# Attention with the values stationary, conv shifts by DMA, score pairs over both groups, and a sixth weight slot

## The chip, the cores and the metric

The kernel runs on the 8 cores of one Trainium2 chip, the same program on each, with no traffic between cores. Each core computes 96 rows of the output: 64 frames of the prompt (one chunk of eight) and 32 rows for the sample request, which only core 0 fills with data. The metric is device microseconds of the slowest core. Engines: TensorE (PE; its weight loads are PEld), VectorE (DVE), ScalarE (ACT), GpSimd (POOL) and SyncE (SP), which issues DMAs. ScalarE issues a few DMAs too (ACTq in the rows). On-chip tiles lie in SBUF; `bank[:, b]` is one of the eight PSUM banks, each 512 floats wide on 128 partitions.

## The reference, cut to what matters

One layer of an encoder: macaron FFN, a token mixer (attention beside a gated short convolution), a second FFN, and a per-layer embedding (PLE).

```python
r = x + 0.5 * rms_norm(swiglu_ffn(rms_norm(x, norm_ffn1_pre), w_ffn1_gate_up, w_ffn1_down), norm_ffn1_post)
z = rms_norm(r, norm_mix_pre) @ w_in            # q | k | v | b | c | xv
# attention: 8 heads of 64, head g*4+j uses k, v of group g (2 groups); own chunk and 2 before, plus the cache
scores = einsum('bcqkgd,bcskd->bckgqs', qc, kb) * ATTN_SCALE      # masked
m = maximum(max(scores), s); e = exp(scores - m)
probs = e / (sum(e) + exp(s - m))                # s: learned sink logit of the head
out = einsum('bckgqs,bcskd->bcqkgd', probs, vb)
# conv: causal, three taps
cin = c_gate * xv
conv = padded[:, 0:t] * w[0] + padded[:, 1:t+1] * w[1] + padded[:, 2:t+2] * w[2]   # two rows before, from a cache
mixed = concatenate([rms_norm(attn_out), rms_norm(b_gate * conv)]) @ w_out
r = r + rms_norm(mixed)
r = r + 0.5 * rms_norm(swiglu_ffn(rms_norm(r), w_ffn2_gate_up, w_ffn2_down))
r = r + rms_norm(sigmoid(rms_norm(r) @ w_ple_gate) * (p @ w_ple_proj))
```

D_MODEL is 1024, D_FF 2816, everything float32.

## The kernel before

**Weights.** All weights are one stream of 84 chunks of 128 x 2048 floats (1 MB), in order of use: 22 for the first FFN's up and gate, 11 for its down, then MIX = 33: k and v (33), q (34, 35), and the conv's c (36, 37), xv (38, 39) and b (40, 41) columns; OUT = 42 to 45 is w_out; FFN2 = 46 to 78; then PROJ and GATE. SyncE loads chunk c into a raw slot: five slots in turn (RAW = 5), and from chunk 50 on three more, which lie over tiles of finished stages (raw5 over xs, raw6 and raw7 over the tiles of the mixer). It waits until VectorE is done with the chunk that was there before (lo_made); chunk 50 waits for the last use of xs, chunk 51 for m_scaled 2 (both halves of the mixer's output scaled) and for the store of cin. One small load goes out behind each of chunks 5 to 12 (LATE): identity, conv weights, sinks, mask, shift matrices, caches, p.

**Splits.** Each product is done in three parts. ScalarE copies the chunk to `whi` in a rounded form (line 347, 1.9 us), VectorE subtracts it to get `wlo` (line 602, 2.3 us), each with four slots. A slot is free when TensorE has used the chunk four before (chunk_used). `rows()` multiplies hi by hi, lo by hi and hi by lo (lines 933 to 935); I call that a triple. `split_half` does half a chunk (lines 355 and 612).

**Order.** Every engine runs a list written out by hand; nothing overtakes within an engine. Waits are on semaphores. In the mixer, with the lines of the profile:

- TensorE: columns of q, turns of q, columns of c, scores of pairs 0 to 2 (line 1053; pair p is heads 2p and 2p+1 in the order g, j; a head of group 0 uses partitions 0 to 63 of qT and kall, one of group 1 64 to 127), columns of xv, scores of pair 3, turns of v, columns of b; then the two shift products (line 1076): a 98 x 96 matrix of ones and zeros times cin (96 rows and two from the cache) gives the rows shifted by one and by two. Then turn_probs(h) (three turns, line 910) and weigh(h) (three products with v, line 1096; the turned probabilities are stationary, 64 columns of v move), heads 0 to 7. Ahead of the last head stand four warm-up products (line 941, `stay_warm`) and the turns of the conv half (turn_mixed(0)). Then w_out: chunks 42 and 43 for the conv half, 44 and 45 for the attention half, with turn_mixed(1) after the first triple of chunk 43.
- ScalarE: exps of a pair (line 464), copies of v to SBUF (475, 476), split(OUT), exps(3), the sinks' exps, the load of the root table, split(OUT+1), copies of the turned probabilities of even heads (489) with split(OUT+2) and split(OUT+3) between; the store of cin (495); then for the conv half and the attention half: square (498), root (500), four rounded operands (505).
- VectorE: soften(pair) (mask, max; 704 to 712), cin (722), soften(3), split(OUT), denominators (727, 729), the two conv products with the shifted rows, out of PSUM (756, 758), copies of odd heads (734), split(OUT+1), adds (763, 766), the conv product (770), half splits of chunks 44 and 45 around mixed(0) and mixed(1) (reciprocal and scale, 740 and 742), mixed_low (750), the attention product with 1/denominator (779), split(FFN2), then the post-norm: sum, gain (792), split(FFN2+1), second gain, root, residuals (815).
- GpSimd: the conv product with the unshifted rows (line 335).

Of the kernel before, what the change touches and what calls it, by code (L numbers as in the profile page):

```python
# [29 lines left out]
F32 = mybir.dt.float32  # L30
F32R = mybir.dt.float32r
# [45 lines left out]
RAW, SPLIT = 5, 4  # L77
# [22 lines left out]
def encoder_layer(nc):  # L100
# [17 lines left out]
    shift_d = inp("shift", NB + 2, 2, NB)  # L118
# [7 lines left out]
    with ctx:  # L126
# [6 lines left out]
        def places(*groups):  # L133
# [19 lines left out]
        mask, shift = sb("mask_sb", [NB, NK]), sb("shift_sb", [NB + 2, 2, NB])  # L153
# [6 lines left out]
        (xs,), (raw5,) = places([("xs", [P, KD, 2, N1], F32R)], [("raw5", [P, W], F32)])  # L160
# [12 lines left out]
        (hs,), (s_sb, pT, c_sb, cin, t_a, t_b, m_nat), (hs2, raw6, raw7) = places(  # L173
            [("hs", [P, KF, 2, N1], F32R)],
            [("s_sb", [NB, NH, NK], F32), ("pT_turned", [P, NH, 3, NB], F32)]
            + [("c_sb", [NB, DA], F32), ("cin_sb", [NB + 2, DA], F32), ("t_a", [NB, DA], F32), ("t_b", [NB, DA], F32)] + [("m_nat", [NB, 2, DA], F32)],
            [("hs2", [P, KF, 2, NB], F32R), ("raw6", [P, W], F32), ("raw7", [P, W], F32)])
# [24 lines left out]
        g_nat_in, conv_cache_in, pre_inverted, q_made, q_turned, queries_made = (  # L202
            sem(n) for n in ("g_nat_in", "conv_cache_in", "pre_inverted", "q_made", "q_turned", "queries_made"))
# [12 lines left out]
        op_lo_made, shifted, conv_step, pv_done, post_gained, post_inverted = (  # L216
            sem(n) for n in ("op_lo_made", "shifted", "conv_step", "pv_done", "post_gained", "post_inverted"))
        h2_lo_made, p_lo_made, h2_made, half_hi_made = (
            sem(n) for n in ("h2_lo_made", "p_lo_made", "h2_made", "half_hi_made"))

        def raw_of(c):
            s = raw_slot(c)
            return raw[:, s] if s < RAW else (raw5, raw6, raw7)[s - RAW][:]
# [33 lines left out]
        TURN_BANKS = (0, 1, 6, 7)  # L257
        C_BANK, X_BANK, B_BANK, V_BANK = 2, 3, 5, 4
        SHIFT_BANKS = (C_BANK, X_BANK)
        PV_BANK = V_BANK  # L260
# [4 lines left out]
        with nc.Block() as block:  # L265

            @block.sync
            def _(sync):

                LATE = ((ident[:], id_d, late_in), (conv_w[:], cw_d, late_in), (sinks[:], sink_d, late_in),  # L270
                        (mask[:], mask_d, late_in), (shift[:], shift_d, late_in),
# [32 lines left out]
            def _(pool):  # L304
# [28 lines left out]
                pool.wait_ge(late_in, 16 * 5)  # L333
                pool.wait_ge(cin_made, 1)
                nc.gpsimd.tensor_tensor(t_b[:], cin[0:NB], conv_w[:, 2], ALU.mult).then_inc(last_tap, 1)

            @block.scalar
            def _(act):
# [111 lines left out]
                act.dma_start(cin[NB:NB + 2], cc_d).then_inc(conv_cache_in, 16)  # L450
# [25 lines left out]
                nc.scalar.activation(v_sb[0:CHUNK, 1], bank[0:CHUNK, V_BANK, P:2 * P], ACT.Copy).then_inc(v_made, 1)  # L476
                split(OUT)
# [4 lines left out]
                split(OUT + 1)  # L482


                for h in range(0, NH, 2):
                    if h == 4:
                        split(OUT + 2)
                    act.wait_ge(p_turned, h + 1)
                    nc.scalar.activation(pT[:, h], bank[:, TURN_BANKS[h % 4], 0:3 * NB].rearrange("p (n q) -> p n q", n=3),
                                         ACT.Copy).then_inc(p_act, 1)  # L490
                    if h == 4:
                        split(OUT + 3)


                act.dma_start(cin_d, cin[0:NB]).then_inc(stored, 16)
                for i, (n, b) in enumerate(MIXED):
                    act.wait_ge(conv_made if n else attn_made, 1)
# [3 lines left out]
                                         scale=1.0 / DA).then_inc(m_rooted, 1)  # L501
                    for k in range(4):
# [93 lines left out]
            def _(dve):  # L596
# [8 lines left out]
                def split_half(c, half):  # L605

                    at = slice(half * (W // 2), (half + 1) * (W // 2))
                    if not half and c == GATE + 1:
                        dve.wait_ge(half_hi_made, 2)
                    else:  # L610
                        dve.wait_ge(hi_made, c + 1)
# [83 lines left out]
                dve.wait_ge(late_in, 16 * 5)  # L695
# [637 lines left out]
```

## Time and profile before

| | us |
|---|---|
| median of 3 runs | 358.13 (356.62 to 362.61) |
| the profiled execution | 358.4 |
| span of its slowest core (3) | 356.6 |
| spans of its cores | 353.2 to 356.6 |

| engine, slowest core | busy us | share |
|---|---|---|
| TensorE | 339.6 | 95% |
| VectorE | 288.3 | 81% |
| ScalarE | 243.9 | 68% |
| GpSimd | 53.2 | 15% |
| DMA | 92.41 MB | 259 GB/s |

The span runs from the first to the last instruction; 1.8 us of the device time lie around it. A busy share is an average over stages. Matmuls are pipelined and their modelled ends overlap the next start, so the last of a run of n passes ends about 0.2 us after the next instruction's start. A float32 product that isn't split shows as two passes.

### The profile page before, as it was taken

What the parts mean: (1) busy time and instruction counts of PE and PEld (TensorE: products, weight loads), DVE (VectorE), ACT (ScalarE), POOL (GpSimd) and SP (SyncE); (2) the same over time, 40 slices, a digit from 0 to 9 for tenths busy, and PEclk for the clock granted to TensorE, in tenths of its full rate; (3) what the DMA queues carried; (4) which work ended last, traced back from release to release, by engine and by line L of the source; (5) the groups of instructions that cost most, each with busy time, mean ns of one, the idle gap of its engine ahead of it and who ended that gap; (6) DMA issues with size and microseconds to landing.
All of it is one profiled execution on the core that took longest, in us unless ns stands there. A gap on an engine that the chain in (4) does not pass through costs nothing.

```text
span 356.6 us, 5058 instructions; the slowest of 8 cores (353.2 to 356.6 us)
## 1 busy us (share of the span) xinstructions
PE 339.6 (95%) x1994; PEld 288.6 (81%) x1994; DVE 288.3 (81%) x328; ACT 243.9 (68%) x324; POOL 53.2 (15%) x69
## 2 busy tenths in 40 slices
PE   8798999999999999999999999999999999998991
PEld 8698999999999999998876678765777777775671
DVE  1578999999999874544999988588999888888784
ACT  4786777666666745453686994659877777777874
POOL 1241233222222123322500100000000000000000
PEclk9999999999999999999999996999999999999998
DMA  6999999766666788484059997997999999999301
GB/s 139 375 315 322 333 340 293 244 231 229 234 235 236 236 289 289 142 280 176 1 162 319 323 279 263 305 333 218 303 331 358 329 339 353 341 352 338 134 2 44
DMA packets 15052, 92.41 MB, mean 259 GB/s; under 512 B 1904, under 2 KB 3250, under 8 KB 4308
## 3 DMA queue, kind: packets, MB, share of 16 engines
q1 hardware_dynamic: 14800, 90.70, 76.3%
q10 hardware_dynamic: 228, 1.38, 1.6%
q8 instruction: 16, 0.26, 0.3%
q14 instruction: 8, 0.07, 0.0%
HBM read 91.16 MB, written 0.92 MB: 258 GB/s over the span
## 4 chain that ended last, share of the span: by engine, by line
PE 79%; DVE 8%; ACT 6%; DMA 3%; issue 2%; POOL 1%; SPq 1%; DVEq 0%; ACTq 0%
PE bank L948 15%; PE bank L933 11%; PE bank L934 11%; PE bank L935 11%; PE bank L952 9%; PE bank L998 9%; PE bank L1002 5%; DMA raw<-w 3%; DVE wlo L602 3%; ACT whi L347 3%; PE bank L910 2%; PE bank L1096 2%; PE bank L927 1%; PE bank L1053 1%; PE bank L921 1%
## 5 line engine op out<-in xcount | busy, mean ns | idle before, releaser
L602 DVE TENSOR_TENSOR wlo<-raw,whi 128x2048 fp32r<-128x2048 f32 x80 | 190.7, 2390 | 7.4 <-ACT whi L347 6.9
L347 ACT ACTIVATE whi<-raw 128x2048 fp32r<-128x2048 f32 x81 | 154.3, 1911 | 27.7 <-PE bank L935 11.5
L948 PE MATMUL bank<-xs,whi 128*128 128x384 f32 x352 | 65.8, 338 | 3.9 <-ACT whi L386 1.7
L933 PE MATMUL bank<-whi,xs 128*96 128x512 f32 (+1 forms) x160 | 63.2, 395 | 1.0 <-DVE xs L822 0.6
L948 PEld LDWEIGHTS bank<-xs,whi 128*128 128x128 f32 x352 | 60.0, 188 | 4.7 <-ACT whi L386 2.1
L934 PE MATMUL bank<-whi,xs 128*96 128x512 f32 (+1 forms) x160 | 61.7, 386 | 0.0
L935 PE MATMUL bank<-wlo,xs 128*96 128x512 f32 (+1 forms) x160 | 61.7, 385 | 0.0
L952 PE MATMUL bank<-xs,wlo 128*128 128x192 f32 x352 | 42.7, 273 | 0.1
L952 PEld LDWEIGHTS bank<-xs,wlo 128*128 128x128 f32 x352 | 42.4, 191 | 0.4 <-DVE wlo L602 0.4
L933 PEld LDWEIGHTS bank<-whi,xs 128*96 128x96 f32 x160 | 26.2, 164 | 11.8 <-DVE wlo L602 2.0
L998 PE MATMUL bank<-hs,whi 128*128 128x384 f32 x176 | 34.6, 341 | 0.0
L935 PEld LDWEIGHTS bank<-wlo,xs 128*96 128x96 f32 x160 | 26.2, 164 | 9.9
L934 PEld LDWEIGHTS bank<-whi,xs 128*96 128x96 f32 x160 | 26.2, 164 | 8.4
L998 PEld LDWEIGHTS bank<-hs,whi 128*128 128x128 f32 x176 | 30.1, 189 | 0.4 <-DVE hs L640 0.4
L397 ACT ACTIVATE half_b<-bank 128x384 f32<-128x384 f32 x22 | 10.7, 484 | 22.4 <-PE bank L952 22.4
L319 POOL TENSOR_TENSOR gate<-gate,rstd 128x192 f32<-128x192 f32 x22 | 15.1, 687 | 71.8 <-DVE gate L645 65.2
L1002 PEld LDWEIGHTS bank<-hs,wlo 128*128 128x128 f32 x176 | 22.2, 191 | 0.0
L1002 PE MATMUL bank<-hs,wlo 128*128 128x192 f32 x176 | 22.2, 272 | 0.0
L663 DVE TENSOR_TENSOR yT<-bank,half_b 128x192 f32<-128x192 f32 x8 | 2.9, 358 | 20.5 <-ACT half_b L419 20.5
L327 POOL TENSOR_TENSOR sq<-sq 128x192 f32<-128x192 f32 x6 | 13.1, 2182 | 32.6 <-ACT sq L421 32.6
L934 PE MATMUL bank<-whi,hs 128*96 128x512 f32 x44 | 17.4, 395 | 0.0
L933 PE MATMUL bank<-whi,hs 128*96 128x512 f32 x44 | 17.4, 395 | 0.0
(146 smaller groups left out, 377.9 us busy)
## 6 DMA issues: line engine op xcount, KB each, us to landing
raw<-w SPq DMA_DIRECT2D x83, 1024.0 KB, 9.8
g_nat_sb<-g_nat ACTq DMA_DIRECT2D x1, 1152.0 KB, 7.8
raw<-w SPq DMA_DIRECT2D x2, 512.0 KB, 8.0
xT_sb<-xT SPq DMA_DIRECT2D x2, 384.0 KB, 6.0
conv_w_sb<-conv_w SPq DMA_DIRECT2D x1, 576.0 KB
cin<-cin_sb ACTq DMA_DIRECT2D x1, 192.0 KB, 6.3
y<-r SPq DMA_DIRECT2D x1, 192.0 KB, 2.1
y<-r SPq DMA_DIRECT2D x2, 96.0 KB, 2.2
```

The lines of the kernel that those rows point to most:

```text
L319: nc.gpsimd.tensor_tensor(gate1[:, f % 2], gate1[:, f % 2], rstd[:, 1], ALU.mult).then_inc(gate_scaled, 1)
L327: nc.gpsimd.tensor_tensor(sq[:, 0], sq[:, 0], sq[:, m], ALU.add).then_inc(y_folded, 1)
L347: nc.scalar.activation(whi[:, c % SPLIT], raw_of(c), ACT.Copy).then_inc(hi_made, 1)
L397: nc.scalar.activation(half_b[:, f % 2], bank[:, f % 2 * 2:f % 2 * 2 + 2, N1:2 * N1], ACT.Copy)\
L602: nc.vector.tensor_tensor(wlo[:, c % SPLIT], raw_of(c), whi[:, c % SPLIT].bitcast(F32), ALU.subtract).then_inc(lo_made, 1)
L933: nc.tensor.matmul(dst, x_hi, hi(c, at, n), start=start, stop=False)
L934: nc.tensor.matmul(dst, x_lo, hi(c, at, n), start=False, stop=False)
L935: return nc.tensor.matmul(dst, x_hi, lo(c, at, n), start=False, stop=stop)
L948: nc.tensor.matmul(bank[:, f % 2 * 2 + part, 0:2 * N1], hi(f, (part * KD + k) * P, P), xs[:, k].rearrange("p a t -> p (a t)"), start=(k == ...
L952: return nc.tensor.matmul(bank[:, f % 2 * 2 + part, 0:N1], lo(f, (part * KD + k) * P, P), xs[:, k, 0], start=False, stop=(k == KD - 1))
L998: nc.tensor.matmul(bank[:, 4 + m % 2, 0:2 * N1], hi(c, at + i * P, P), hs[:, k + i].rearrange("p a t -> p (a t)"), start=(k + i == 0), sto ...
L1002: mm = nc.tensor.matmul(bank[:, 4 + m % 2, 0:N1], lo(c, at + i * P, P), hs[:, k + i, 0], start=False, stop=(k + i == KF - 1))
```

## The change

1. **Slots.** RAW is 6; the three further slots are called grown0 to grown2, and they come into use from chunk 51 on.
2. **Score pairs.** Pair p is now head p of group 0 and head p of group 1. All tiles by head (s_sb, pT, sinks) are in the order 2j + g.
3. **Shifts.** The shift matrices and the two products on TensorE are gone. ScalarE waits for cin, then issues three DMAs: rows 0 to 94 of cin to rows 1 to 95 of c_sb, rows 0 to 93 to rows 2 to 95 of t_a, and one cached row to c_sb's row 0; a fourth, the two cached rows to t_a, goes out earlier, where the load of cin's cached rows was. They stand ahead of split(OUT). VectorE waits once for all four and multiplies in place. What the shift must not carry from the sample to the prompt is zero in the conv weights, which are now per core.
4. **Turns.** All eight heads' probabilities are turned ahead of the weighing, in the order 0, 2, 4, 6, 1, 3, 5, 7, into eight places of six banks. ScalarE copies those at places 0, 2, 3, 5, 6, VectorE those at 1, 4, 7. The turn at place 6 waits for ScalarE's first copy, that at place 7 for VectorE's first.
5. **Weighing.** weigh(g) has v of all 128 columns stationary and moves the turned probabilities of four heads, 384 columns: three products a group. The result is the output turned, with the 64 rows of the group of use; ScalarE and VectorE copy it to oT, and four turns after the second triple of w_out bring it back to rows (ATTN_BANK). w_out's first rows and norm_attn_out are permuted on the host.
6. **Order.** The four warm-up products are gone; turn_mixed(1) comes after the third triple of chunk 43; splits move as the diff shows, chunk 45's whole split behind mixed_low(1) on VectorE.

```diff
-RAW, SPLIT = 5, 4
+RAW, SPLIT = 6, 4
@@ names
+        TURN_ORDER = (0, 2, 4, 6, 1, 3, 5, 7)
+        TURN_BANKS = (0, 1, 6, 7, 2, 3, 0, 1)
+        ACT_TURNS, DVE_TURNS = (0, 2, 3, 5, 6), (1, 4, 7)
+        PV_BANKS = (V_BANK, 7)
+        ATTN_BANK = V_BANK
@@ ScalarE
-                act.dma_start(cin[NB:NB + 2], cc_d).then_inc(conv_cache_in, 16)
+                act.dma_start(t_a[0:2], cc_d).then_inc(shifted_in, 16)
...
+                act.wait_ge(cin_made, 1)
+                act.dma_start(c_sb[1:NB], cin[0:NB - 1]).then_inc(shifted_in, 16)
+                act.dma_start(t_a[2:NB], cin[0:NB - 2]).then_inc(shifted_in, 16)
+                act.dma_start(c_sb[0:1], cc_d[1:2]).then_inc(shifted_in, 16)
                 split(OUT)
                 exps(3)
...
                 load_roots()
-                split(OUT + 1)
-                for h in range(0, NH, 2):
-                    if h == 4:
-                        split(OUT + 2)
-                    act.wait_ge(p_turned, h + 1)
+                for at in ACT_TURNS:
+                    act.wait_ge(p_turned, at + 1)
...
+                    if at == 3:
+                        split(OUT + 1)
+                split_half(OUT + 2, 0)
+                act.dma_start(cin_d, cin[:]).then_inc(stored, 16)
                 for i, (n, b) in enumerate(MIXED):
+                    if i:
                         split(OUT + 3)
...
+                    if i == 0:
+                        act.wait_ge(pv_done, 1)
+                        nc.scalar.activation(oT[0:DH], bank[0:DH, PV_BANKS[0], 0:4 * NB].rearrange("p (j t) -> p j t", j=4), ACT.Copy)\
+                            .then_inc(o_act, 1)
+                        split_half(OUT + 2, 1)
@@ VectorE
-                dve.wait_ge(shifted, 1)
-                nc.vector.tensor_tensor(c_sb[:], bank[0:NB, SHIFT_BANKS[0]], conv_w[:, 1], ALU.mult).then_inc(conv_step, 1)
-                dve.wait_ge(shifted, 2)
-                nc.vector.tensor_tensor(t_a[:], bank[0:NB, SHIFT_BANKS[1]], conv_w[:, 0], ALU.mult).then_inc(conv_step, 1)
-                odd_head(1)
-                odd_head(3)
-                split(OUT + 1)
+                dve.wait_ge(shifted_in, 16 * 4)
+                nc.vector.tensor_tensor(c_sb[:], c_sb[:], conv_w[:, 1], ALU.mult).then_inc(conv_step, 1)
+                turned_copy(1)
+                nc.vector.tensor_tensor(t_a[:], t_a[:], conv_w[:, 0], ALU.mult).then_inc(conv_step, 1)
+                turned_copy(4)
...
-                odd_head(5)
+                turned_copy(7)
...
-                odd_head(7)
+                split_half(OUT + 1, 0)
+                mixed(0)
+                split_half(OUT + 1, 1)
+                dve.wait_ge(pv_done, 2)
+                nc.vector.tensor_copy(oT[DH:P], bank[DH:P, PV_BANKS[1], 0:4 * NB].rearrange("p (j t) -> p j t", j=4)).then_inc(o_dve, 1)
+                mixed_low(0)
+                dve.wait_ge(rden_made, 1)
+                dve.wait_ge(attn_turned, 1)
...
                 split_half(OUT + 2, 0)
+                mixed(1)
                 split_half(OUT + 2, 1)
...
                 mixed_low(1)
+                split(OUT + 3)
                 split(FFN2)
@@ TensorE
                 def scores(pair):
+                    for g in range(2):
                         part = slice(g * DH, (g + 1) * DH)
+                        mm = nc.tensor.matmul(bank[0:NB, SCORE_BANKS[pair] + g, 0:NK], qT[part, pair], kall[part, :], start=True, stop=True)
...
-                for n, b in enumerate(SHIFT_BANKS):
-                    nc.tensor.matmul(bank[0:NB, b], shift[:, n], cin[:], start=True, stop=True).then_inc(shifted, 1)
...
+                def weigh(g):
+                    heads = pT[:].rearrange("p (j g) n q -> p g j n q", g=2)
                     for n, (_, size) in enumerate(KEYS):
+                        mm = nc.tensor.matmul(bank[:, PV_BANKS[g], 0:4 * NB], v_sb[0:size, n], heads[0:size, g, :, n],
                                               start=(n == 0), stop=(n == 2))
+                    mm.then_inc(pv_done, 1)
...
                 pe.wait_ge(scaled, 4)
+                for at in range(4):
+                    turn_probs(at)
+                pe.wait_ge(cin_made, 1)
+                for at in (4, 5):
+                    turn_probs(at)
+                pe.wait_ge(p_act, 1)
+                turn_probs(6)
+                pe.wait_ge(p_dve, 1)
+                turn_probs(7)
                 pe.wait_ge(v_made, 1)
+                pe.wait_ge(p_act, 3)
+                weigh(0)
+                pe.wait_ge(p_act, 5)
+                pe.wait_ge(p_dve, 3)
+                weigh(1)
+                turn_mixed(0)
...
+                            if (i, half, k) == (0, 0, 1):
+                                pe.wait_ge(o_act, 1)
+                                pe.wait_ge(o_dve, 1)
+                                for j in range(4):
+                                    tr = turn(bank[0:NB, ATTN_BANK, j * P:(j + 1) * P], oT[:, j], P)
+                                tr.then_inc(attn_turned, 1)
+                            if (i, half, k) == (0, 1, 2):
                                 turn_mixed(1)
```

## Rows read from the trace of the kernel before

**Rows 1.** The cores: span of each, and its mean granted TensorE clock.
```profile
core 0: 355.0 us, clock 0.995
...
core 3: 356.6 us, clock 0.986
```

**Rows 2.** Windows of core 0: stretch, its length, busy us of each engine, clock, DMA share, GB/s.
```profile
208.40:220.40 12.00, 11.60 (x90) 9.11 (x88) 11.11 (x20) 9.55 (x16) 0.00 (x0) 1.00 0.80 271
...
231.80:327.00 95.20, 92.98 (x426) 64.87 (x425) 85.53 (x70) 74.29 (x71) 0.00 (x0) 1.00 1.00 340
```

**Rows 3.** Waits of core 5, 290 to 335 us: total, times, longest.
```profile
ACT whi L347 <- DMA raw<-w: 0.9, 1, 0.9
```

**Rows 4.** Timeline of TensorE, core 0: start, duration, line, tiles, count, idle before.
```profile
193.18 2.47 PE L1053 MATMUL bank<-kall,qT 64*96 64x320 f32 x12
...
201.34 1.31 PE L1053 MATMUL bank<-kall,qT 64*96 64x320 f32 x4
...
208.46 1.88 PE L1076 MATMUL bank<-cin_sb,shift_sb 98*96 98x512 f32 x4
210.18 1.16 PE L910 MATMUL bank<-ident_sb,s_sb 96*128 96x96 f32 x12
...
215.67 2.51 PE L1096 MATMUL bank<-v_sb,pT_turned 128*96 128x64 f32 x18
218.02 1.11 PE L941 MATMUL bank<-ones 128*128 128x128 f32 x8
...
220.40 0.44 PE L933 MATMUL bank<-whi,xs 128*96 128x512 f32 x1 [0.18 <-DVE xs L750]
```

**Rows 5.** Timeline of VectorE, core 0.
```profile
203.82 0.74 DVE L722 SCALAR_TENSOR_TENSOR cin_sb<-bank,stat,c_sb 96x512 f32<-96x512 f32 x1
...
209.52 0.69 DVE L756 TENSOR_TENSOR c_sb<-bank,conv_w_sb 96x512 f32<-96x512 f32 x1 [0.28 <-PE bank L1076]
...
215.27 0.45 DVE L734 COPY pT_turned<-bank 128x288 f32<-128x288 f32 x1
...
216.66 1.21 DVE L612 TENSOR_TENSOR wlo<-raw,whi 128x1024 fp32r<-128x1024 f32 x1
...
232.90 0.68 DVE L792 TENSOR_TENSOR xn<-bank,g_nat_sb 96x512 f32<-96x512 f32 x1
```

**Rows 6.** Timeline of ScalarE, core 0 (ACTq: its queue issues a DMA).
```profile
186.08 0.80 ACTq L450 DMA_DIRECT2D cin_sb<-cconv  x1
...
197.87 1.91 ACT L347 ACTIVATE whi<-raw 128x2048 fp32r<-128x2048 f32 x1 [3.85 <-DMA raw<-w]
...
204.70 1.91 ACT L347 ACTIVATE whi<-raw 128x2048 fp32r<-128x2048 f32 x1
...
214.86 0.34 ACTq L495 DMA_DIRECT2D cin<-cin_sb  x1
...
216.41 0.63 ACT L498 ACTIVATE junk<-m_nat 96x512 f32<-96x512 f32 x1 [0.50 <-DVE m_nat L770]
...
217.17 0.29 ACT L500 ACTIVATE stat<-stat,eps 96x1 f32<-96x1 f32 x1
```

**Rows 7.** The page's DMA queues: packets, MB, share of 16 engines.
```profile
q1 hardware_dynamic: 14800, 90.70, 76.3%
q10 hardware_dynamic: 228, 1.38, 1.6%
```

**Rows 8.** DMA of core 0, 219.5 to 222 us.
```profile
q10 hardware_dynamic: 112, 0.20, 20.5%
```

**Rows 9.** DMA of core 0, 203.5 to 205 us: the one issue, us to its landing.
```profile
raw<-w SPq DMA_DIRECT2D x1, 1024.0 KB, 9.3
```

**Rows 10.** DMA of core 0, 215.2 to 219.5 us: packets of SyncE's queue.
```profile
q1 hardware_dynamic: 103, 0.84, 69.3%
```

**Rows 11.** Windows of core 5 at the start.
```profile
8.40:11.70 3.30, 0.94 (x6) 0.88 (x6) 0.90 (x1) 1.50 (x3) 1.55 (x2) 1.00 1.01 356
11.70:15.10 3.40, 3.40 (x15) 3.40 (x14) 2.87 (x6) 2.82 (x7) 0.59 (x1) 0.50 1.06 386
```

More of the change, by code:

```diff
@@ L152, in encoder_layer @@
         conv_w, sinks, nsinks = sb("conv_w_sb", [NB, 3, DA]), sb("sinks_sb", [NB, NH]), sb("nsinks", [NB, NH])
-        mask, shift = sb("mask_sb", [NB, NK]), sb("shift_sb", [NB + 2, 2, NB])
+        mask = sb("mask_sb", [NB, NK])
         p_raw, p_split = sb("p_raw", [P, KP, NB]), sb("p_split", [P, KP, 2, NB], F32R)
@@ L1049, in scores @@
                 def scores(pair):
-                    for n in range(2):
-                        g, j = divmod(2 * pair + n, 4)
+                    for g in range(2):
                         part = slice(g * DH, (g + 1) * DH)
-                        mm = nc.tensor.matmul(bank[0:NB, SCORE_BANKS[pair] + n, 0:NK], qT[part, j], kall[part, :], start=True, stop=True)
+                        mm = nc.tensor.matmul(bank[0:NB, SCORE_BANKS[pair] + g, 0:NK], qT[part, pair], kall[part, :], start=True, stop=True)
                     mm.then_inc(scored, 1)
@@ L1249, in _core_constants @@
     mask = np.full((NB, NK), never, np.float32)
-    shift = np.zeros((NB + 2, 2, NB), np.float32)
+    taps = np.ones((NB, 3), bool)
     first_chunk = max(2 - core, 0)
@@ L1259, in _core_constants @@
         for t in range(NB):
-            s = t - n - 1
-            if s >= 0 and not (core == 0 and t >= DEC > s):
-                shift[s, n, t] = 1
-    shift[NB + 1, 0, 0] = shift[NB, 1, 0] = shift[NB + 1, 1, 1] = 1
-    return mask, shift
+            if core == 0 and t >= DEC > t - n - 1:
+                taps[t, 1 - n] = False
+    return mask, taps
 def kernel(**a):
@@ L1302 @@
         p = slots(a["p_prompt"][0, 0], a["p_sample"][0, 0], core)[B0:]
-        mask, shift = _core_constants(core)
+        mask, taps = _core_constants(core)
+        conv_w = np.where(taps[:, :, None], np.broadcast_to(layer["conv_w"], (NB, 3, DA)), np.float32(0))
         own = {"xT": x.reshape(N1, KD, P).transpose(2, 1, 0), "pT": p.reshape(NB, KP, P).transpose(2, 1, 0),
-               "mask": mask, "shift": shift}
+               "mask": mask, "conv_w": conv_w}
         in_maps.append({**shared, **{n: np.ascontiguousarray(v) for n, v in own.items()}})
```

95 lines of the change are left out of this document (34 added, 61 removed).

## The prediction

> **What bounds the kernel now.** I read the spans of the cores first: core 3 ends last, at 356.6 us, with a mean clock of 0.986; core 0 is the longest of the others, 355.0 [rows 1]. Then core 0 cut into stages: TensorE is busy 11.60 of the 12.00 us of attention, 208.4 to 220.4, and 98% of the second FFN, where the DMA share is 1.00 as well [rows 2]. So two things are near their limit: TensorE nearly everywhere, and the weight stream in the second FFN. The waits say which ends last: on core 5 one split waits 0.9 us for a weight chunk near the end [rows 3]; there is no more to win from the stream than that. I follow core 0, since core 3 has a dip of its clock in this stage (its mean of 0.986 tells of one).
>
> Through attention the chain on core 0 is TensorE: scores, the two shift products at 208.46, turns, weighing, w_out from 220.40 [rows 4]. VectorE is almost as full, in a fixed order: cin at 203.82, the multiply of the first shifted rows at 209.52, and the second gain of the post-norm at 232.90 [rows 5]. The reader should hold on to the last: everything after that gain (FFN 2, PLE) hangs on it, 122 us that the change doesn't touch.
>
> **What TensorE saves.** (1) Scores: 12 passes take 2.47 us, of which 4 use the other half of the rows and run beside the 8; 4 passes of one half alone take 1.31 [rows 4]. With each pair over both halves, 8 passes in each half, all side by side, need about 8 x 0.31 = 2.5 against 2.47 + 1.31: 1.3 saved. (2) The shift products, 1.72 from 208.46 to 210.18. (3) Weighing: now 8 heads of 6 passes, 0.77 a head (18 passes in 2.51, the last one's tail of 0.2 taken off [rows 4]), 6.1 in all. The new form is 2 groups of 6 passes with 384 columns; a pass of 512 columns takes 0.43 (4 from 208.46 to 210.18 [rows 4]), so one of 384 takes 0.32, 3.9 in all: 2.2 saved. (4) The warm-up products, 1.11 with the tail, 0.9 [rows 4]. Added: 4 turns of the output, 0.3. That is 5.9 us off TensorE. It counts only if nothing else is late.
>
> **What is late: the shifted rows.** Before, VectorE got them from TensorE at 209.52. Now it waits for four DMAs, and behind that single wait are queued on VectorE: the copy that TensorE needs for its last turned head, a second and third copy that the second weighing needs, the conv products, the residual splits of w_out. When do they land?
> - *Issue.* cin is made at 204.56 (203.82 + 0.74 [rows 5]). ScalarE then issues three; two like ones took 0.80 and 0.34 [rows 6]. So 204.6 to about 206.0, and the split of chunk 42 moves from 204.70 [rows 6] to 206.0. VectorE's own part of that chunk then ends about 210.2, its denominators 210.6, so VectorE is ready at 210.6.
> - *Width.* The page's totals show how a transfer is dealt out. Queue 10 (ScalarE's) moved 228 packets [rows 7]: 96 rows twice with 16 completions each is 224, and the two-row cache load is the other 4, two rows and two completions, so it ran on two engines. On queue 1 (SyncE's) there are 103 transfers, one packet a row: 83 chunks 10,624, the first chunk's halves 512, x 256, six tiles of 128 rows (gT, identity, cached k and v, p, k out) 768, the rows of conv_w, sinks, mask and shift 386, v out 320, y 288. They sum to 13,154; 14,800 were counted [rows 7], which leaves 1,646 completions, 2 short of 103 x 16. One transfer has a row count that 16 doesn't fit, the shift matrices with 98 rows: 14 engines of 7 rows. So rows are dealt in equal parts, to the largest number of engines up to 16 that divides them. The change moves 95 rows (5 engines of 19) and 94 rows (2 engines of 47). The Trainium skill speaks against the change with the same rule ("DMA: Bandwidth & Descriptors", section "Why a DMA increments its semaphore by 16 and not by 1") and adds that the engines used are the lowest-numbered: by that both shifts share two engines and the wait is the longer of the two below.
> - *Price of a row.* The store of cin took 20.5% of 16 engines for 2.5 us, 8.2 us for 96 rows of 2 KB [rows 8]: 0.085 each. 47 rows are 4.0 us; if both shifts share two engines, 66 rows are 5.6. No row tells which; I take 5.6, supposing that dealing begins at the same engine each time. With sixteen engines it would be 12 rows, 1.0.
> - *Queue ahead.* At 203.93 a weight chunk is issued that lands 9.3 us later, 213.2 [rows 9]: the engines have that much to do. Does a transfer of ScalarE's queue wait for it? The store of cin was issued at 214.86 [rows 6]; from 215.2 to 219.5 only queue 1 moved data [rows 10], and queue 10's 112 packets all came after [rows 8]. So yes, as far as one chunk ahead shows.
> - *Landing.* 213.2 + 5.6, less up to 1 since the two engines need not be the chunk's slowest: 218.3 (call it D). Bounds: ready at 210.6 (hidden) below, 213.2 + 5.6 + one more chunk's share of 3.1 above, 222. I take 218.3, nearest to the rows.
>
> **From D on**, by durations in [rows 5, 6]; the same instructions follow each other about 0.07 closer than their durations. VectorE: multiply, copy, multiply, copy, two adds, copy, conv product (0.69 for each of 96x512, 0.45 a copy) end at D+4.6. TensorE meanwhile turns the last head at D+1.1, weighs group 0 to D+3.4 and group 1, which waits for the third copy, to D+5.9. ScalarE's square and root take 1.05 (216.41 to 217.46): D+5.7. Scale: D+6.3, turned D+6.7. VectorE has two half splits (1.15 each) and the output copy (0.45) to D+8.0; first residual, w_out starts at D+8.3. Two triples of w_out (0.69 each) and the output turns: D+10.0. Then product 0.69, square and root 1.05, scale 0.6: attention's half is scaled at D+12.4; TensorE comes to turn it at D+13.4, after seven triples. Residuals to D+15.3, chunk 45's whole split to D+17.5 (before it was done ahead of these residuals, now behind), chunk 46 to D+19.8, first gain D+20.5, chunk 47 to D+22.8, second gain. Now it is 23.4 after the multiply (232.90 - 209.52 [rows 5]). So the chain gets 0.6 shorter: TensorE's 5.9 are mostly lost, VectorE's order leads.
>
> **Clock.** After about 209.9 TensorE has nothing until D+1.1, nine idle us. On core 5 TensorE was busy 0.94 of 3.30 us at the start, which was followed by a granted clock of 0.50, the 1.2 GHz level, from 11.7 to 15.1 [rows 11]. Half speed doubles the second weighing (+1.9) and w_out's first two triples (+1.4) at worst, nothing if it is back by then: I take 1.4. The removed warm-up is the cover that would help there.
>
> **Priced at nothing.** The sixth slot: on core 0 it ends a wait of 3.85 us of ScalarE for a weight chunk at 197.87 [rows 6], but VectorE behind it is full in order. In FFN 2 it adds slack to a stream that costs 0.9 at most [rows 3]. With D late, chunk 50's slot comes free with the half split at D+13.6, 231.9; it lands some 5 us later, and its split is behind the second gain, 241.1, so the stream stays hidden. Without that cover each chunk late costs 3.1 (1.05 MB at 340 GB/s [rows 2]).
>
> **Sum.** On core 0: (218.3 - 209.5) - 0.6 + 1.4 = +9.6; 355.0 + 9.6 = 364.6. Core 3's excess over core 0, 1.6, I put down to its present dip of the clock, which it trades for the common one, so I let core 0 end last. The profiled execution took 358.4 with a longest span of 356.6, 1.8 outside; its median is 0.3 lower. 364.6 + 1.8 - 0.3 = 366.1, so **366**, 2.2% above 358.1.
>
> **Rivals.**
> - *Hidden transfer* (the other side): the shifts overtake the weights and spread widely, D under 210.6. Then 210.6 + 22.8 = 233.4, +0.5 on core 0, and core 3's dip is gone: 357.5. For: a row takes only 0.085. Against: the store of cin had moved nothing 4.6 us after its issue, with one chunk ahead [rows 6, 10]. It decides where D falls under 210.6. Chance 0.10.
> - *Sixteen engines after all*, behind the weights: D = 213.2 + 1.1; +4.8 - 0.6 + 1.0 = +5.2; 361.7. Against: the packet counts [rows 7]. 0.17.
> - *Queues take turns*: the shifts go in between two weight chunks. Then both start about 208.9 and end 214.5, D = 215.3, 363; or the second waits for one more chunk and it is as forecast. The store of cin can't tell this from first come, first served, as it had one chunk ahead. [...] 0.10.
> - *Longer*: weight chunks issued later cut in on the two engines, D = 222, or the clock stays down through w_out: 371. 0.13.
> - The likeliest, as summed: 0.50, its own range 362.5 to 369.5.
>
> **Range and chances.** About 2% (7.2 us) is what a measurement here tells from no change. Over 365.3 lie 0.3 of the likeliest's 0.5, the longer case and little else: slower 0.44. Faster by 2% would be under 351; only an unseen gain does that: 0.03. Within 2%: 0.53, though the likeliest single value is just outside. Leaving out the hidden case and the tail above, the range is 358.5 to 371.
>
> **What would show it.** VectorE idle before its first conv multiply, about 8 us, ended by the DMA; the 94-row shift landing 12 us or more after its issue; a gap of TensorE of 9 us before the last turned head; a clock of 0.5 behind it on all cores; w_out starting 8.3 after the landing. If the multiply starts before 211, or TensorE has no gap, the forecast is wrong and 357.5 holds. If the landing is at 214, the width was wrong.

## The result, and the profile after

The changed kernel took 373.2 us (median of 10; 371.8 to 375.0) beside 357.6 for the kernel before: 1.044 times, interval 1.041 to 1.046. Slower, and 7 us over the 366 that was forecast, outside the range. Executions in a slower state of the chip, one of the kernel before (362.6) among them, are left out of the times and ratios here and below.

The cores of the profiled execution (374.2 us), which answer to [rows 1]:

```profile
core 0: 367.4 us, clock 0.966
core 1: 372.4 us, clock 0.961
...
core 6: 371.7 us, clock 0.957
```

Every core lost; core 0 went from 355.0 to 367.4, but cores 1 and 6 are another 4 to 5 us behind it. The mean clock is down everywhere, which 0.995 against 0.966 says of core 0. The page shows where, in its 40 slices of core 1:

```profile
DVE  1668999999999673728999426597899989998784
...
PEclk9999999999999999999999955799999999999997
...
q10 hardware_dynamic: 426, 1.77, 1.7%
...
PE 66%; DVE 13%; DMA 9%; ACT 8%; issue 2%; SPq 1%; ACTq 1%; DVEq 0%
PE bank L961 14%; PE bank L965 9%; PE bank L1011 8%; PE bank L946 8%; PE bank L947 8%; PE bank L948 8%; DVE wlo L614 6%; PE bank L1015 5%; DMA raw<-w 5%; DMA c_sb<-cconv 4%; ACT whi L349 4%; PE bank L1099 2%; PE bank L923 1%; PE bank L940 1%; DVE xn L805 1%
```

Slices are 9.3 us. VectorE is 4 and 2 tenths busy in the 23rd and 24th (204.8 to 223.4 us), the granted clock at 5, 5 and 7 tenths from the 24th (0.50 is the 1.2 GHz level), and the chain that ended last has 4% in the shifts' queue, "DMA c_sb<-cconv". Queue 10 has 426 packets for 228 [rows 7]: 198 more, and 95 + 5, 94 + 2, 1 + 1 are 198. So the two shifts were dealt to 5 and to 2 engines, as the prediction reckoned from the page of before. (By the Trainium skill, "DMA: Bandwidth & Descriptors", section "Why a DMA increments its semaphore by 16 and not by 1", the count is the largest up to 16 that divides the partitions; this trace agrees.)

VectorE of core 0, whose rows answer to [rows 5] (start, duration, line, tiles; in brackets the idle time before and what ended it):

```profile
203.20 0.74 DVE L734 SCALAR_TENSOR_TENSOR cin_sb<-bank,stat,c_sb 96x512 f32<-96x512 f32 x1
...
210.65 0.20 DVE L741 RECIPROCAL rden<-rden 96x8 f32<-96x8 f32 x1
218.54 0.69 DVE L769 TENSOR_TENSOR c_sb<-c_sb,conv_w_sb 96x512 f32<-96x512 f32 x1 [7.70 <-DMA c_sb<-cconv]
...
227.93 0.56 DVE L786 COPY oT<-bank 64x384 f32<-64x384 f32 x1 [2.10 <-PE bank L1099]
...
231.31 0.69 DVE L791 TENSOR_TENSOR m_nat<-bank,rden 96x512 f32<-96x512 f32 x1 [1.60 <-PE bank L923]
...
243.64 0.68 DVE L805 TENSOR_TENSOR xn<-bank,g_nat_sb 96x512 f32<-96x512 f32 x1
```

The multiply, 4.96 us after cin before, comes 14.60 after it, behind a 7.7 us wait for the DMAs (the wait is put down to the one-row load, the last of the four on the queue). The second gain is 25.10 behind the multiply, before 23.38. ScalarE's issues and TensorE on the same core (ACTq: ScalarE's queue issues a DMA), for [rows 6] and [rows 4]:

```profile
203.97 0.88 ACTq L481 DMA_DIRECT2D c_sb<-cin_sb  x1
204.89 0.66 ACTq L482 DMA_DIRECT2D t_a<-cin_sb  x1
205.59 0.61 ACTq L483 DMA_DIRECT2D c_sb<-cconv  x1
206.30 1.91 ACT L349 ACTIVATE whi<-raw 128x2048 fp32r<-128x2048 f32 x1 [3.86 <-issue]
```

```profile
192.81 1.86 PE L1066 MATMUL bank<-kall,qT 64*96 64x320 f32 x12
...
200.36 0.78 PE L1066 MATMUL bank<-kall,qT 64*96 64x320 f32 x4
...
211.27 0.47 PE L923 MATMUL bank<-ident_sb,s_sb 96*128 96x96 f32 x3 [1.50 <-ACT pT_turned L493]
219.66 0.74 PE L923 MATMUL bank<-ident_sb,s_sb 96*128 96x96 f32 x3 [7.92 <-DVE pT_turned L746]
220.19 7.71 PE L1099 MATMUL bank<-pT_turned,v_sb 128*128 128x384 f32 x12
...
244.83 0.30 PE L923 MATMUL bank<-ident_sb,r 96*128 96x96 f32 x1 [1.12 <-DVE r L828]
```

TensorE has a gap of 7.9 us before the last turned head, then the weighing at 7.7 us for 12 passes, and a second, small gap of 1.12 us at 243.7, just behind the start of the second gain. The clock in windows (columns as in [rows 2]: the clock is the third number from the end), first core 0, then core 1:

```profile
218.50:226.00 7.50, 6.34 (x11) 2.60 (x11) 7.22 (x12) 2.10 (x5) 0.00 (x0) 0.50 0.00 0
...
243.60:251.00 7.40, 5.79 (x22) 3.88 (x22) 4.49 (x14) 2.26 (x8) 0.00 (x0) 0.77 1.02 385
```

```profile
213.80:237.70 23.90, 14.48 (x31) 7.43 (x32) 9.16 (x18) 7.94 (x14) 0.00 (x0) 0.50 0.28 101
```

On core 0 the granted clock is 0.50 from 212.6 to 226.2 and again from 246.7 to 250.1; on core 1 once, for 23.9 us. What that does to the work of core 1 is seen in its TensorE:

```profile
222.97 9.13 PE L1099 MATMUL bank<-pT_turned,v_sb 128*128 128x384 f32 x12
...
234.03 0.63 PE L947 MATMUL bank<-whi,xs 128*96 128x512 f32 x1
...
238.48 0.39 PE L948 MATMUL bank<-wlo,xs 128*96 128x512 f32 x1
```

In three stages per core, with the boundaries used in the prediction (multiply, second gain, end):

| | cin to multiply | multiply to second gain | second gain to end |
|---|---|---|---|
| core 0 before | 4.96 | 23.38 | 122.08 |
| core 0 after | 14.60 | 25.10 | 123.74 |
| core 1 after | 16.39 | 28.61 | 122.46 |
| all cores after | 14.4 to 16.5 | 24.9 to 28.9 | 122.1 to 123.9 |

So core 0 lost 9.0 (the multiply at 218.54 for 209.52) + 1.7 + 1.7 = 12.4 us, and core 1 is 2.8 later at the multiply and 3.5 longer in the chain than core 0, and 1.3 shorter behind it: 5.0 in all. Three questions stand: how much of the late landing is width and how much the queue ahead; what the clock costs and why it stays down; and what the rest of the change is worth without the shifts.

### The profile page after: what moved, and what is told of

Same layout as the page of the kernel before. It is cut to its first block, busy times and chain, and to the rows that moved or that the text cites. A ratio compares the mean times of both kernels' runs of the same rounds, so it can differ in the third digit from the quotient of the medians.

```text
span 372.4 us, 4976 instructions; the slowest of 8 cores (365.3 to 372.4 us)
## 1 busy us (share of the span) xinstructions
PE 339.9 (91%) x1950; PEld 284.3 (76%) x1950; DVE 288.3 (77%) x328; ACT 244.4 (66%) x327; POOL 53.1 (14%) x69
## 4 chain that ended last, share of the span: by engine, by line
PE 66%; DVE 13%; DMA 9%; ACT 8%; issue 2%; SPq 1%; ACTq 1%; DVEq 0%
PE bank L961 14%; PE bank L965 9%; PE bank L1011 8%; PE bank L946 8%; PE bank L947 8%; PE bank L948 8%; DVE wlo L614 6%; PE bank L1015 5%; DMA raw<-w 5%; DMA c_sb<-cconv 4%; ACT whi L349 4%; PE bank L1099 2%; PE bank L923 1%; PE bank L940 1%; DVE xn L805 1%
## 5 line engine op out<-in xcount | busy, mean ns | idle before, releaser
L614 DVE TENSOR_TENSOR wlo<-raw,whi 128x2048 fp32r<-128x2048 f32 x68 | 163.3, 2408 | 8.3 <-ACT whi L349 8.0
L349 ACT ACTIVATE whi<-raw 128x2048 fp32r<-128x2048 f32 x68 | 129.7, 1911 | 27.3 <-PE bank L1015 10.4
L614 DVE TENSOR_TENSOR wlo<-grown,whi 128x2048 fp32r<-128x2048 f32 x12 | 27.4, 2286 | 0.4 <-ACT whi L349 0.3
L349 ACT ACTIVATE whi<-grown 128x2048 fp32r<-128x2048 f32 x12 | 22.9, 1913 | 4.1 <-PE bank L948 4.1
L675 DVE TENSOR_TENSOR yT<-bank,half_b 128x192 f32<-128x192 f32 x8 | 2.9, 358 | 20.5 <-ACT half_b L421 20.5
## 6 DMA issues: line engine op xcount, KB each, us to landing
grown<-w SPq DMA_DIRECT2D x12, 1024.0 KB, 16.1
```

What stands on the lines that cost most here:

```text
L349: nc.scalar.activation(whi[:, c % SPLIT], raw_of(c), ACT.Copy).then_inc(hi_made, 1)
L614: nc.vector.tensor_tensor(wlo[:, c % SPLIT], raw_of(c), whi[:, c % SPLIT].bitcast(F32), ALU.subtract).then_inc(lo_made, 1)
```

## The experiments

Ratios are to the kernel before, measured beside each. "Multiply" is its start after cin ends, "chain" from there to the second gain, "tail" from there to the end.

**e4_before_dma**: the kernel before with this one part of the change.

```diff
+                act.wait_ge(cin_made, 1)
+                act.dma_start(c_sb[1:NB], cin[0:NB - 1]).then_inc(shifted_in, 16)
+                act.dma_start(t_a[2:NB], cin[0:NB - 2]).then_inc(shifted_in, 16)
+                act.dma_start(c_sb[0:1], cc_d[1:2]).then_inc(shifted_in, 16)
                 split(OUT)
...
@@ TensorE
-                for n, b in enumerate(SHIFT_BANKS):
-                    nc.tensor.matmul(bank[0:NB, b], shift[:, n], cin[:], start=True, stop=True).then_inc(shifted, 1)
```

> The kernel before with this one part of the change: the shifts by DMA, at the same place of ScalarE's list; heads, weighing, slots and score pairs as before. Theory: multiply 14 to 16 us after cin instead of 5, at 218 to 221; the second weighed head waits for VectorE's copy behind it, so TensorE idles some 7 us and the clock halves: 367 to 374, the whole loss. Rival (the values-stationary weighing and its order carry a good part of it): 360 to 365.

Measured: 373.8 us, 1.047 (1.045 to 1.050). Multiply +14.3 to +16.1, chain 27.1 to 29.7, the clock at half for 20 to 27 us on every core. This part alone brings the whole loss: its interval overlaps that of the whole change (1.041 to 1.046).

**e2_pe_shift**: the changed kernel with the shift products back on TensorE, all else as changed.

```diff
-                act.dma_start(c_sb[1:NB], cin[0:NB - 1]).then_inc(shifted_in, 16)
-                act.dma_start(t_a[2:NB], cin[0:NB - 2]).then_inc(shifted_in, 16)
...
@@ VectorE
-                dve.wait_ge(shifted_in, 16 * 4)
-                nc.vector.tensor_tensor(c_sb[:], c_sb[:], conv_w[:, 1], ALU.mult).then_inc(conv_step, 1)
+                dve.wait_ge(shifted, 1)
+                nc.vector.tensor_tensor(c_sb[:], bank[0:NB, SHIFT_BANKS[0]], conv_w[:, 1], ALU.mult).then_inc(conv_step, 1)
...
@@ TensorE
+                for n, b in enumerate(SHIFT_BANKS):
+                    nc.tensor.matmul(bank[0:NB, b], shift[:, n], cin[:], start=True, stop=True).then_inc(shifted, 1)
```

> The changed kernel with the shifts back on TensorE, as two products ahead of the turned heads (the turns into the two banks that they fill wait for the multiplies); all else as changed. Theory (the landing of the shifts and what the clock makes of it are the whole loss): multiply at about 209, no gap of TensorE over 2 us, no half clock, 355 to 359. Rival (the new order, the weighing or the splits cost too): 361 or more.

Measured: 358.5 us, 1.003 (1.001 to 1.005). Multiply +4.40 on every core, chain 23.4 to 23.7. So the rest of the change, all together, brings no gain. TensorE of core 1:

```profile
208.04 1.88 PE L1113 MATMUL bank<-cin_sb,shift_sb 98*96 98x512 f32 x4
...
212.36 4.85 PE L1098 MATMUL bank<-pT_turned,v_sb 128*128 128x384 f32 x12
...
218.61 0.45 PE L945 MATMUL bank<-whi,xs 128*96 128x512 f32 x1 [1.07 <-DVE xs L761]
```

and VectorE:

```profile
220.75 0.69 DVE L790 TENSOR_TENSOR m_nat<-bank,rden 96x512 f32<-96x512 f32 x1 [1.61 <-PE bank L922]
```

The weighing takes 4.85 at full clock, and the next product starts 4.68 behind its start: 0.39 a pass, where the prediction took 0.32. And what TensorE saves turns into waits: TensorE 1.07 us for the residual splits ahead of w_out, VectorE 1.61 us for the turned output, which stands behind two triples of w_out. On five of the eight cores a new dip follows at 233 to 240 us (core 1, windows):

```profile
236.20:239.70 3.50, 3.50 (x12) 2.41 (x11) 1.27 (x5) 0.96 (x4) 0.00 (x0) 0.51 0.97 288
```

**e1_wide**: both shifts move all 96 rows, into tiles with two spare rows.

```diff
-                act.dma_start(c_sb[1:NB], cin[0:NB - 1]).then_inc(shifted_in, 16)
-                act.dma_start(t_a[2:NB], cin[0:NB - 2]).then_inc(shifted_in, 16)
+                act.dma_start(c_w[1:NB + 1], cin[:]).then_inc(shifted_in, 16)
+                act.dma_start(t_w[2:NB + 2], cin[:]).then_inc(shifted_in, 16)
```

> The changed kernel with both shifts moving 96 rows instead of 95 and 94 (the targets are two rows taller, the spare rows are never read). Theory (few engines and the chunk ahead): the two shifts then take 12 rows on each of 16 engines, 1.0 us instead of 5.6, and land some 13 to 14.5 us after cin less 4 to 5, that is 9.5 to 11 us after it instead of 14.4 to 16.4; the first conv multiply starts at about 213 to 215, the idle time of TensorE is 4 to 5 us shorter, and the time is 364 to 368. Rival (the weight chunks ahead alone set the landing): multiply still 14 us or more after cin, 372 to 374.

Measured: 367.2 us, 1.029 (1.027 to 1.031). Multiply +8.9 to +9.7: sixteen engines save 5 to 7 us of the landing. On core 0:

```profile
212.99 0.69 DVE L772 TENSOR_TENSOR c_sb<-c_sb,conv_w_sb 96x512 f32<-96x512 f32 x1 [2.97 <-DMA c_sb<-cconv]
```

But the chain stays at 25.3 to 28.6: the clock still goes down. TensorE's gap ahead of the last turned head is only 2.1 to 3.4 us now, for 7.7 to 9.4 in the changed kernel, and half clock still lasts 10.2 to 17.1 us.

**e7_hold**: SyncE holds chunk 45 and those behind it until the shifts are in, so that nothing new is put ahead of them.

```diff
+                    if c == OUT + 3:
+                        sync.wait_ge(shifted_in, 16 * 4)
```

> The changed kernel, narrow shifts and all, with one edit: SyncE holds chunk 45 and those behind it back until the shifts have landed. At 204 us no weight chunk is then ahead of the shifts. Theory (half of the landing time is the chunks ahead and beside, half the few engines): the shifts land 7 to 8.5 us after cin, about when VectorE is ready (7.2 after cin), the gap of TensorE is 1 to 3 us, 358 to 362. Rival (the few engines alone are slow, whatever else the queues hold): 12 us or more after cin, over 368.

Measured: 366.9 us, 1.026 (1.022 to 1.029). Multiply +9.5 on every core, later than expected and earlier than the rival had it: a miss between both. The eight cores agree within 0.04 us, where those of the changed kernel spread over 2; so the spread comes from the weights. The time gained is 6.3 us, about what the multiply gained: the chain is still 24.8 to 29.0, with half clock for 10.2 to 20.5 us around a gap of 2.5 to 2.9. On core 0, TensorE behind the gap, then the window of half clock:

```profile
214.93 0.74 PE L925 MATMUL bank<-ident_sb,s_sb 96*128 96x96 f32 x3 [2.88 <-DVE pT_turned L748]
...
213.60:230.70 17.10, 14.98 (x32) 7.75 (x33) 9.66 (x19) 7.31 (x15) 0.00 (x0) 0.50 0.84 269
```

What takes 9.5 us with no weight chunk in the way? DMA of core 0, 208.5 to 213.5 us in 40 slices (busy tenths of the 16 engines, GB/s), the shifts' rows and, at the end, the store of cin:

```profile
DMA  3000302004000030010110111101011111108989
GB/s 49 33 16 33 49 16 16 0 0 33 0 0 16 33 49 16 33 33 33 33 49 33 66 49 49 66 33 66 33 66 49 49 49 49 66 33 262 279 229 311
```

The slices are 0.125 us. Until the last four, which are the store, the queues move at most 66 GB/s with nearly all of the 16 engines idle; the same engines moved 385 in the window of core 0 above. That is the cost of the width, alone.

**e8_hold_wide**: both edits.

> Both edits: chunks held back until the shifts have landed, and shifts of 96 rows. Theory: they land 4 us after cin, VectorE never waits for them, multiply 7.2 after cin (set by ScalarE's three issues ahead of the split), 357.5 to 360: the kernel with the shifts on TensorE, within 1.5 us. Rival (ScalarE's issues or held chunks cost by themselves): 361 or more.

Measured: 363.2 us, 1.015 (1.011 to 1.018); the 357.5 to 360 I had expected was missed, the rival's 361 and more came. The multiply is at +6.4 and no longer waits for the shifts, so they are hidden. What it waits for is ScalarE, core 0:

```profile
203.12 0.62 ACTq L486 DMA_DIRECT2D c_sb<-cin_sb  x1
203.78 0.60 ACTq L487 DMA_DIRECT2D t_a<-cin_sb  x1
204.42 0.46 ACTq L488 DMA_DIRECT2D c_sb<-cconv  x1
204.98 1.92 ACT L354 ACTIVATE whi<-raw 128x2048 fp32r<-128x2048 f32 x1 [3.39 <-issue]
```

```profile
206.93 2.29 DVE L619 TENSOR_TENSOR wlo<-raw,whi 128x2048 fp32r<-128x2048 f32 x1 [1.88 <-ACT whi L354]
...
209.45 0.64 DVE L774 TENSOR_TENSOR c_sb<-c_sb,conv_w_sb 96x512 f32<-96x512 f32 x1
```

Three issues stand ahead of ScalarE's split, 1.9 us, and VectorE's half of that split is behind it: with a free transfer, too, the multiply is 2 us later than with TensorE's shift (+4.40). Two dips of the clock remain (core 0 at 210.8 to 217.6 and 238.1 to 241.5): chain 23.5 to 25.2, tail 123.7 to 124.1 on seven cores.

The four together, multiply after cin:

| | weights ahead | weights held |
|---|---|---|
| 95 and 94 rows | 14.4 to 16.5 | 9.5 |
| 96 rows | 8.9 to 9.7 | 6.4 (not the shifts) |

Width costs 5 to 7 behind the weights and 3.1 or more without them; the weights cost 5 to 7 on the narrow transfer and 2.5 or more on the wide one.

**e3_warm**: the changed kernel with warm-up products in the gap; nothing reads their results.

```diff
                 turn_probs(6)
+                pe.wait_ge(p_act, 3)
+                stay_warm(32, 7)
                 pe.wait_ge(p_dve, 1)
```

> The changed kernel with 32 warm-up products (8 us of work whose result nothing reads) on TensorE in its gap ahead of the last turned head. Theory (the clock costs 2 to 6 us on top of the late rows): the multiply stays 14 to 16 us after cin, the clock stays at 1.0, from multiply to second gain 23 to 24 us on every core instead of 24.9 to 28.9, and the time is 366 to 369. Rival (the slow weighing is hidden under VectorE's own order, the clock is a symptom only): 372 to 374.

Measured: 369.1 us, 1.034 (1.033 to 1.036). The landing is as late as in the changed kernel (+14.7 to +16.6), but the chain is 22.84 to 22.88 on cores 0, 1, 2, 4, 5 and 23.7 to 24.5 on the others. TensorE of core 0:

```profile
211.40 9.04 PE L954 MATMUL bank<-ones 128*128 128x128 f32 x64
...
220.53 4.85 PE L1099 MATMUL bank<-pT_turned,v_sb 128*128 128x384 f32 x12
...
226.93 0.44 PE L946 MATMUL bank<-whi,xs 128*96 128x512 f32 x1 [1.23 <-DVE xs L763]
```

with the clock at 1.00 for all of 218.5 to 227. This gives the clock its price: 25.10 - 22.84 = 2.3 us on core 0, 28.61 - 22.87 = 5.7 on core 1. Where on core 1: from the multiply to w_out 12.20 for 8.39, mostly the weighing (9.13 for 5.01), and from w_out's start to the turned output's product 3.81 for 2.14, two triples and the turns.

**e5_pe_shift_warm**: e2 with more products behind w_out (read by nothing as well).

```diff
-                stay_warm(9, 0)
+                stay_warm(13, 0)
```

> Shifts back on TensorE (as in the run that put them there), and four more warm-up products behind w_out, 13 for 9. In that run five of eight cores have a granted clock of 0.5 for 3.4 us at 233 to 239, behind an idle time of 1.1 us, and take 1.6 us longer after the second gain. Theory (the dip follows from the idle time, as VectorE's gains now come later than w_out's end): the dip is gone on most cores, 356 to 357.5. Rival (the dip has another cause): unchanged, 358 to 359.

Measured: 357.6 us, 1.000 (0.997 to 1.003). The idle time before the first turn of r is 0.22 for 1.11, no core dips behind the second gain, tail 122.1 to 122.5 on seven cores (one has 123.4 without a dip, which I can't explain). Over all executions the mean clock of the cores is 0.993, as before, and 0.990 in e2. That the time falls too is not clear of noise, as the intervals of e2 and e5 overlap. TensorE of core 1:

```profile
232.59 0.30 PE L922 MATMUL bank<-ident_sb,r 96*128 96x96 f32 x1 [0.22 <-DVE r L827]
```

**e10_wide_warm**: e1 with both warm-ups (10 in the gap, 13 behind w_out): what is left of the loss with cheap remedies.

> The changed kernel with shifts of 96 rows, ten warm-up products in TensorE's gap, and thirteen instead of nine behind w_out. Theory: the multiply stays 9 to 9.7 us after cin, from there to the second gain 22.9 to 24 us instead of 25.3 to 28.5, no dip behind it (122.2 instead of 123.9), 360 to 362.5. Rival (what is left of the loss is not the clock): 366 or more.

Measured: 362.5 us, 1.012 (1.006 to 1.019). Multiply +8.7 to +9.9, chain 22.8 to 24.4, tail 122.1 to 122.4 on seven cores. The time is at the upper end of what I had expected. The multiply is still about 4 us later than before, which is the 1.2% that is left.

**e6_pe_shift_raw5** and **e11_before_raw6**: the sixth slot, taken from e2 and given to the kernel before (RAW is the only line).

> Shifts back on TensorE, and five raw slots instead of six (the further three slots as before). Theory (weights are not late anywhere but for parts of a us): the same time as with six, within 0.8 us of it. Rival (the sixth slot carries a gain that the rest gives back): 1.5 to 3 us slower than with six.

> The kernel before with six raw slots for five and nothing else. Theory (weights are late by at most a us, on some cores, near the end): 0 to 0.8 us faster. Rival (the slot is worth what it was worth behind the new order, 3 to 4 us): 353 to 355.

Measured: e11 357.7 us, 1.000 (0.998 to 1.002), nothing, and e6 362.3 us, 1.011 (1.007 to 1.014) against e2's 1.003. I had expected e6 to be as e2; its rival (1.5 to 3 us slower) was right, with 0.8% or 2.7 us between the two ratios. Waits of core 7, 230 to 345 us, in e6:

```profile
ACT whi L351 <- DMA raw<-w: 8.8, 8, 1.9
...
ACT whi L351 <- DMA grown<-w: 5.3, 6, 1.7
```

In e2 the same view of that core has no wait for a DMA. From 208 to 234 us the queues of core 7 moved 7.11 MB before, 6.31 in e2 and 5.91 in e6: the new order of splits gives the slots back later, and with five of them the stream is late in the second FFN, where [rows 2] shows it at its limit. TensorE then runs dry and the clock goes too (core 7, windows):

```profile
320.00:338.00 18.00, 14.09 (x52) 9.04 (x51) 12.39 (x12) 11.70 (x13) 0.00 (x0) 0.81 0.89 294
```

**e9_turns_first**: e2 with the four turns of the output ahead of w_out's first triple, turn_mixed(1) two triples earlier.

```diff
                 turn_mixed(0)
+                pe.wait_ge(o_act, 1)
+                pe.wait_ge(o_dve, 1)
+                for j in range(4):
+                    tr = turn(bank[0:NB, ATTN_BANK, j * P:(j + 1) * P], oT[:, j], P)
+                tr.then_inc(attn_turned, 1)
...
-                            if (i, half, k) == (0, 1, 2):
+                            if (i, half, k) == (0, 1, 0):
                                 turn_mixed(1)
```

> Shifts back on TensorE; the four turns of attention's output stand ahead of w_out's first triple instead of behind the second, and the conv half's successor is turned after the first triple of chunk 43 instead of the third; nine warm-up products as before. Theory (VectorE's order from the conv multiply to the second gain sets the stage, and 1.6 us of it are a wait for these turns): second gain 22 us after the multiply instead of 23.5, 355 to 356.5, about 0.4% under the kernel before. Rival (the stage is TensorE's after all): 357.5 to 359.

Measured: 355.8 us, 0.995 (0.993 to 0.998), the fastest of all. The chain is 21.6 to 21.9. TensorE of core 1:

```profile
217.14 0.61 PE L922 MATMUL bank<-ident_sb,oT 128*96 128x128 f32 x4 [0.72 <-DVE oT L785]
217.51 0.47 PE L945 MATMUL bank<-whi,xs 128*96 128x512 f32 x1
```

The turns fill a gap that was idle in e2 (1.07 there), so they cost 0.37 us of TensorE's time where it waited anyway, and VectorE's 1.61 us wait is gone. No core has half clock behind the second gain, with the nine warm-up products of e2: the idle time there is gone too. So the change without its shifts, and with this move, is 0.5% faster than the kernel before, more than the interval but not much; without the move it was 1.003.

## Why the prediction was wrong, step by step

The direction was right, and so was the outline: the shifts land late, and VectorE's queue stands behind that one wait. The size was not, 366 for 373.2. The step that failed is **Clock**, the term "I take 1.4", and next to it two assumptions: that everything after the second gain is untouched, and that core 0 ends last. On core 1, which ended last, the 7.8 us between the sum and the profiled execution are 4.4 in the chain (the clock cost 5.7 and not 1.4), 3.0 of landing (D = 221.3 for 218.3) and 0.4 of tail.

- *Landing, D = 218.3*: measured 218.54 on core 0, 217.4 to 221.3 over the cores, inside the bounds. Issues to 206.2 (206.0 forecast), VectorE ready at 210.85 (210.6). The count of engines was right (426 packets). How D was put together was not, and on core 0 two misses cancel, which is luck. The forecast let all rows follow a chunk that lands at 213.2 and then take 5.6. Queue lines of core 0, changed kernel, for 203.5 to 208.5, 208.5 to 211.3, and 216 to 217.4 us (columns as in [rows 7]):

```profile
q1 hardware_dynamic: 213, 1.60, 95.4%
...
q10 hardware_dynamic: 105, 0.20, 18.9%
...
q1 hardware_dynamic: 8, 0.07, 11.2%
q10 hardware_dynamic: 10, 0.01, 2.7%
```

  The first shift row moves at 208.7, 4.0 us sooner than the sum has it (218.3 - 5.6), and the 95 rows are through by 211.3. The last of the 94 rows is through at 217.7, so the rows took 9.0 us and not 5.6, and VectorE starts another 0.8 later. A row of its own took the 0.08 us that was reckoned. In e7, with nothing else in flight, the same rows still needed 7.5 us (205.9 to 213.4), 1.9 over the sum, because some took 0.2 to 0.5 us each; why is open.
- *Chain, 22.8*: 22.84 in e3, where the clock was kept up. The finding that VectorE's order leads and TensorE's savings are mostly lost held: e2, 1.003.
- *Clock, 1.4*: measured 2.3 on core 0 and 5.7 on core 1; core 6 has as long a chain (28.9). My "at worst" was 3.3: the second weighing doubled, 1.9, and two triples, 1.4. Both groups ran at half speed, and both count (4.1 us over e3 on core 1), as the first no longer hides behind VectorE's copies. The model I had for the length was [rows 11], where half clock lasted 3.4 us; here it lasted 13.65 us on core 0 and 23.9 on core 1, with the engine busy 88% of 221.3 to 237.5. Nor does the length follow the gap: in e1 and e7 a gap a third as long left 10.2 to 20.5 us. That row was of another stage with another mix of products, and I used its duration without a bound above.
- *Tail, "the change doesn't touch"*: it does, by a second dip. Before, the warm-up ended 0.1 us ahead of the first turn of r (233.96 and 234.08 on core 0); in the new order w_out ends earlier against the second gain, 1.12 us are idle, and five cores show half clock for 3.4 us there, with a tail of 123.7 to 123.9 for the others' 122.1 to 122.5. e2 against e5 shows the idle time as a cause: four products more, no dip. It is not the whole cause, as three cores of e2 had the same idle time and no dip.
- *Core 0 ends last*: core 1 had the latest landing (D = 221.3) and the longest dip: 5.0 us behind core 0. My rival "longer" had this as D = 222 *or* clock down through w_out, 371, at 0.13; core 1 had both. In the ten other executions core 0 never ended last either. A maximum over eight cores should be charged at the upper end of the spread, not on one core. The 364.6 for core 0 was 2.8 short (0.2 at D, 0.9 in the chain, 1.7 in the tail), the slowest core added 5.0: 7.8 on the profiled 374.2, for which the sum gave 366.4.
- *TensorE saves 5.9*: it saves about 4.8, of which 3.1 are left in e2, where the shifts are back. Scores 1.86 + 0.78 for 2.47 + 1.31, 1.1 saved (1.3 forecast); the weighing 4.68 for 6.1, 1.4 saved (2.2 forecast), since a pass of 384 columns takes 0.39 and not three quarters of 0.43; output turns 0.37. It changed nothing in the sum.
- *Priced at nothing, the sixth slot*: in the changed kernel no wait of core 0 from 230 to 345 us ends with a weight chunk, so the price held there. The reason it held is the delay: in e2, without the late shifts, the slot is what keeps the stream hidden (1.011 without it, 1.003 with it). The changed kernel with five slots was not tried.
- *Rivals*: "hidden" fell (7.7 us of wait), "sixteen engines" fell by 426 packets, and e1 shows what it would have given: 367.2, not 361.7, as the clock goes down all the same. For "hidden" the sum gives 357.0 and not 357.5 (355.0 + 0.5 + 1.5). "Take turns" came true in part. The prediction said that [rows 8, 10] can't tell turns from first come, first served; they speak for the latter, as the store of cin moved nothing until the chunk ahead of it was through. The changed kernel shows both: nothing of the shifts moves until 208.7, behind chunks issued before them, but from 216.05 to 217.4, with a chunk issued at 210.57, two engines serve a shift row (0.08 us) and a weight row (0.31 us) in turn. So a later chunk does cut in, as "longer" had it. Why the clock came back at 226.2 on core 0 and only at 237.7 on core 1 stays open.

## What to carry to other kernels

A copy between partitions on a queue that shares the engines with a saturated weight stream is no free replacement of a 1.7 us matmul: it costs its issues on the engine that issues it, its width (pad to a row count that sixteen divides) and the queue ahead. Then charge an idle TensorE twice, for the gap and for the clock behind it, on the worst core and with the whole length of dense work that follows as the upper bound; and look for the next place where an engine that is now early falls idle. Savings on an engine that another's order keeps waiting show only when that order is moved too: moving e9's turns took about 1.8 us out of the chain (21.6 to 21.9), which the 3.1 us that TensorE saves in e2 had not shortened at all (23.4 to 23.7, before 23.0 to 23.4 on the cores without a dip).

## What the runs showed of the hardware that was not expected

- Half clock with a gap of 7.7 to 9.4 us lasted 13.65 to 23.9 us in the changed kernel and up to 27.3 in e4, though TensorE was busy for 6.54 us of it on core 0 and 14.48 on core 1, where the weighing ran from 222.97 to 232.10 at 0.50 throughout. With a gap of 2.1 to 3.4 us (e1, e7) it lasted 10.2 to 20.5. With 64 small products in the gap (e3, core 0) 0.50 lasted 3.4 us, 211.6 to 215.0.
- A gap of only 1.1 us among dense work went with a dip of 3.4 us on five of eight cores in e2; with 0.22 on none in e5.
- Rows of one queue waited for a chunk that another queue had issued before them (5.2 us for the store of cin in the kernel before), but took turns with the rows of a chunk issued later (changed kernel, core 0, 216.05 to 217.4).
- Shifts on 5 and 2 engines with no new chunk ahead of them still took 9.5 us after cin, on all eight cores within 0.04.
- A weighing pass with 384 columns takes 0.39 us (4.68 / 12), a pass of a shift product with 512 columns 0.43 [rows 4]: not in proportion.
- Score passes over both halves side by side: 12 in 1.86 us and 4 in 0.78, where 12 took 2.47 with only four of them beside others.
